# Layer 2 of a four-layer backbone: border columns of the preceding norm first, modulation tiles redistributed, two norms in blocks of 512 columns

**Profiler page.** How to read it: one execution, slowest core, us unless ns; L and a number is a source line. 1 busy time by engine, 2 the same in 40 slices (tenths; PEclk the granted TensorE clock), 3 DMA queues, 4 the chain that set the end, 5 groups by cost and what they waited for, 6 DMA issues and landing times.

```text
span 2768.6 us, 28573 instructions; the slowest of 8 cores (2738.7 to 2768.6 us)
## 1 busy us (share of the span) xinstructions
PE 2330.0 (84%) x10056; PEld 1020.3 (37%) x10260; DVE 1669.5 (60%) x2076; ACT 1282.7 (46%) x1176; POOL 82.5 (3%) x153
## 2 busy tenths in 40 slices
PE   0798769999999999999999946989899944457995
PEld 0233323444444444444444412434344411123442
DVE  4699976634722665663466647767766658754124
ACT  1699935430422432652053246312655558865202
POOL 0000000000000000000000000000000000000000
PEclk9999977999999999999999978999999967788997
DMA  9610283666644232275675412555574311022442
GB/s 271 207 23 16 48 272 76 153 145 151 175 107 76 47 60 46 53 163 128 152 168 114 77 31 54 130 146 132 135 147 82 68 31 31 4 54 49 77 76 77
DMA packets 60924, 280.33 MB, mean 101 GB/s; under 512 B 13936, under 2 KB 14064, under 8 KB 40048
## 3 DMA queue, kind: packets, MB, share of 16 engines
q0 software_dynamic: 28624, 147.40, 30.2%
q1 hardware_dynamic: 32160, 131.09, 13.9%
HBM read 413.21 MB, written 12.65 MB: 154 GB/s over the span
## 4 chain that ended last, share of the span: by engine, by line
PE 60%; DVE 14%; issue 9%; ACT 9%; DMA 6%; SPq 2%; DVEq 0%; ACTq 0%; POOLq 0%
PE ps L528 58%; DMA arena<-wmodT 4%; PE ps L540 2%; ACT arena L867 1%; DVE arena L1301 1%; DVE arena L1307 1%; DVE arena L1185 1%; DMA arena<-xT 1%; DVE arena L1437 1%; ACT arena L879 1%; DVE arena L1268 1%; SPq L1997 1%; DVE arena L1562 1%; SPq L1975 1%; DVE arena L1549 1%
## 5 line engine op out<-in xcount | busy, mean ns | idle before, releaser
L528 PE MATMUL ps<-arena 128*128 128x512 bf16 x9436 | 2164.2, 388 | 335.5 <-ACT arena L1021 93.6
L528 PEld LDWEIGHTS ps<-arena 128*128 128x128 bf16 x9632 | 948.7, 99 | 1544.8 <-issue 508.7
L913 ACT ACTIVATE arena<-ps,arena 128x1024 bf16<-128x1024 f32 x224 | 247.4, 1110 | 308.1 <-PE ps L528 269.6
L1185 DVE SCALAR_TENSOR_TENSOR arena<-arena 128x1024 f32<-128x1024 f32 x192 | 232.2, 1220 | 230.9 <-DMA arena<-wmodT 230.8
L835 ACT ACTIVATE arena<-arena 128x1024 bf16<-128x1024 f32 x112 | 117.4, 1049 | 522.9 <-DVE arena L1268 522.9
L1268 DVE SCALAR_TENSOR_TENSOR arena<-ps,arena 128x1024 f32<-128x1024 f32 x112 | 142.9, 1282 | 340.5 <-PE ps L528 338.7
L1340 DVE TENSOR_TENSOR arena<-arena 128x1024 bf16<-128x1024 bf16 x224 | 152.5, 689 | 241.6 <-ACT arena L913 241.4
L867 ACT ACTIVATE arena<-arena 128x1024 bf16<-128x1024 f32 x88 | 104.0, 1231 | 92.8 <-DVE arena L1307 92.6
L1968 POOL DMA_DIRECT2D arena<-wstream x136 | 72.4, 533 | 2490.6 <-PE ps L528 2457.6
L834 ACT ACTIVATE arena<-arena 128x1024 bf16<-128x1024 f32 x56 | 59.0, 1054 | 187.2 <-DVE arena L1268 186.9
L879 ACT ACTIVATE arena<-arena 128x1024 f32<-128x1024 f32 x104 | 126.3, 1232 | 32.4 <-DVE arena L1307 32.2
(11 more groups left out here) (170 smaller groups left out, 1202.9 us busy)
## 6 DMA issues: line engine op xcount, KB each, us to landing
arena<-wstream POOLq DMA_DIRECT2D x136, 1024.0 KB, 9.6
arena<-wmodT SPq DMA_DIRECT2D x148, 512.0 KB, 5.5
arena<-wmodT SPq DMA_DIRECT2D x11, 2048.0 KB, 16.5
arena<-xT SPq DMA_DIRECT2D x8, 1024.0 KB, 27.8
xsp<-arena SPq DMA_DIRECT2D x8, 1024.0 KB, 28.1
arena<-xsp SPq DMA_DIRECT2D x8, 1024.0 KB, 12.3
yT<-arena SPq DMA_DIRECT2D x8, 512.0 KB, 3.4
arena<-wgates POOLq DMA_DIRECT2D x2, 1024.0 KB, 12.7
```

The costliest lines, as they stand in the source:

```text
L528: ins = e.matmul(PS[p][:, b], lhsT=ws[i], rhs=xs[i][:, b], start=(i == 0), stop=(i == n - 1))
L913: e.activation(out=HID[j], in_=PS[bank['up', l, h, j]], func=AF.Relu, bias=V('b1', l * 32 + j)).then_inc(*relu.up((l, h, j)))
L1185: e.scalar_tensor_tensor(out=wm, in0=wm, scalar=1.0, in1=SB, op0=ALU.mult, op1=ALU.mult, accum_out=MODL[l][:, n:n + 1]).then_inc(*modp.up( ...
```

**Timings so far.**

| what | before |
| --- | --- |
| median of 3 runs | 2759.61 us |
| the profiled execution: its time / span of its slowest core | 2770.11 / 2768.6 us |
| TensorE matmuls busy (share of the span) | 2330.0 us (84%) |
| VectorE / ScalarE busy | 1669.5 us (60%) / 1282.7 us (46%) |
| chain that ended last | PE 60%, DVE 14%, issue 9%, ACT 9%, DMA 6% |
| mod_tile reductions, L1185: x192, mean of one, idle before them | 1220 ns; 230.9 us, of it 230.8 us for the DMA of wmodT |
| norm passes, L1301 and L1307: x112 each, mean of one | 1217 and 1216 ns |
| TensorE's granted clock, 1620 to 1640 / 1640 to 1660 / 1680 to 1700 us | 0.50 / 0.72 / 0.70 |
| VectorE busy, 1740 to 1760 / 1760 to 1780 / 1780 to 1830 us | 18.61 of 20 / 17.76 of 20 / 19.96 of 50 us |

**Reference program.**

```python
def pool_mixer(x, w, scale):        # layer 2; windows 2, 4, 8, 16 by groups of 256 channels
    ...
    d = (jnp.concatenate(pooled, axis=-1) - xf).astype(x.dtype)
    y = jnp.einsum('btgc,gcd->btgd', d.reshape(bsz, T, N_POOL_GROUPS, POOL_GROUP), w)
    return y.reshape(bsz, T, D_MODEL) * scale

def trunk(x, cond, h0_all, p):
    for i in range(DEPTH):
        mod = jax.nn.silu(cond) @ p['w_mod'][i] + p['b_mod'][i]
        sh1, sc1, g1, sh2, sc2, g2 = jnp.split(mod[:, None, :], 6, axis=-1)
        h = x * (1 + sc1) + sh1
        ...                          # out = the layer's mixer of h
        x = layer_norm(ALPHA * x + g1 * out, p['ln_g'][i, 0], p['ln_b'][i, 0])
        h = x * (1 + sc2) + sh2
        f = squared_relu_mlp(h, p['mlp_w1'][i], p['mlp_b1'][i], p['mlp_w2'][i], p['mlp_b2'][i])
        x = layer_norm(ALPHA * x + g2 * f, p['ln_g'][i, 1], p['ln_b'][i, 1])
```

**Patch.** Norm (3, 0) first subtracts and multiplies only its last 8 columns, for all eight tiles in two operations; the border takes these columns with scale and shift folded into one activation for each tile. The norm's other columns are treated in twelve steps after the z additions of the out products (four subtractions stand in the border's own code), and its scaling on ScalarE goes beside the half-1 up products. Norms (4, 1) and (6, 0) are treated as two blocks of 512 columns, and the first four up products after them take the first block for all four units, then the second. Layer 3's modulation columns: 12 tiles instead of 17 beside layer 2's half-1 up products, and five beside its half-0 down products; the sums of columns 16 to 48 follow after those.

```diff
-    _w3 = [4, 7, 10, 13] + list(range(15, 28))
+    _w3 = [5, 8, 11, 14, 16, 18, 20, 21, 23, 24, 26, 27]
...
-                            (('w1', 0), _w1)):
+                            (('w1', 0), _w1), (('w2', 0), range(5) if _l == 3 else ())):
...
-            _tail('w1', 13 + 5 * _c + _d, (_w, _c))
+            _tail('w1', (14, 18, 23)[_c] + _d, (_w, _c))
...
+    def blocks_of(ln, h):
+        if (ln, h) == (3, 0):
+            return (slice(0, HT - 8),)
+        return (slice(0, 512), slice(512, 1024)) if (ln, h) in ((4, 1), (6, 0)) else (slice(0, HT),)
...
+        def four_by_blocks(l, h, g):                         # TensorE, in mlp for q == 0
+            ps = [pair() for _ in range(4)]
+            for jj in range(4):
+                claim(ps[jj], (relu, (l, h, jj)))
+                bank['up', l, h, jj] = ps[jj]
+            for b in blocks_of(2 * l, h):
+                for jj in range(4):
+                    for k in range(C):
+                        e.wait_ge(*h_mod.at((2 * l, h, k, b.start)))
+                        ins = e.matmul(PS[ps[jj]][:, b], lhsT=w8(g, jj)[k], rhs=H[k][:, half(h)][:, b], start=(k == 0),
+                                       stop=(k == 7))
+                    if b.start:
+                        ins.then_inc(*mm.up(('up', l, h, jj)))
...
                 if (l, h) == (2, 1) and j < 16 and j % 2 == 0:      # ScalarE, up
+                    steps(first_x, 1)
                     pool_first(j // 2)
...
-                if (18 <= j <= 25 if l == 0 else 1 <= j <= 8) and rest is not None:
+                if (18 <= j <= 25 if l == 0 or (l, h) == (2, 1) else 1 <= j <= 8) and rest is not None:
                     steps(rest, 1)
...
-            run_out(side)                                     # ScalarE, pool_border
+            steps(side, 2)
+            e.wait_ge(*derv.at(('B', 1)))
+            e.wait_ge(*xn.at(('end', 1)))
             for c in range(C):
-                e.wait_ge(*hx.at((3, 0, c)))
-                ins = e.activation(out=he[:, c, 0:8], in_=X[c][:, HT - 8:HT], func=AF.Identity, bias=modcol(2, 0, c),
-                                   scale=der(2, 'op1', c))
+                ins = e.activation(out=he[:, c, 0:8], in_=X[c][:, HT - 8:HT], func=AF.Identity, bias=der(1, 'gb2', c),
+                                   scale=der(1, 'ga2', c))
...
+            for b in blocks_of(ln, h):                        # VectorE, norm
+                for c in range(C):
+                    xa = X[c][:, half(h)][:, b]
+                    ...
+                    e.tensor_tensor(out=xa, in0=xa, in1=MEAN[:, b], op=ALU.subtract).then_inc(*xn.up((ln, h, c, 0, b.start)))
+                    yield
+                e.wait_ge(*rstd.at((ln, h)))
+                for c in range(C):
+                    ...
+                    e.tensor_tensor(out=xa, in0=xa, in1=RSTD[:, b], op=ALU.mult).then_inc(*xn.up((ln, h, c, 1, b.start)))
+                    xn.same((ln, h, c), (ln, h, c, 1, b.start))
+                    yield
...
                     z_add(ln, h, mo)                          # VectorE, out_proj
+                    if l == 2:
+                        steps(side, (1, 1, 1, 1, 1, 2, 2, 3)[mo])
...
-            mod_sum(l + 1, 16, 48)                            # VectorE, mlp, between up and down of half 0
-            derive_branch(l + 1)
-            derive_h(l + 1)
-            derive_x(l + 1)
+            if l < 2:
+                derive_rest(l + 1)
             for mo in range(C):
                 z_sum(2 * l + 1, 0, mo)
...
+                    mods_in(3, ('w2', 0, mo))
+            if l == 2:
+                derive_rest(3)
             return norm(2 * l + 1, 0)
...
+            steps(side, 1)                                    # VectorE, pool_border
+            for c in range(C):
+                e.wait_ge(*zsq.at((3, 0, c)))
+            e.tensor_tensor(out=XEND, in0=XEND, in1=MEAN[:, HT - 8:HT].unsqueeze(1).broadcast_to([P, C, 8]),
+                            op=ALU.subtract).then_inc(*xn.up(('end', 0)))
+            steps(side, 2)
+            e.wait_ge(*rstd.at((3, 0)))
+            e.wait_ge(*xn.at(('end', 0)))
+            e.tensor_tensor(out=XEND, in0=XEND, in1=RSTD[:, HT - 8:HT].unsqueeze(1).broadcast_to([P, C, 8]),
+                            op=ALU.mult).then_inc(*xn.up(('end', 1)))
+            steps(side, 2)
             he, n = segs(HE, 24), 8 * 24
             e.wait_ge(*hpool.at('border'))
```

More of the change, by code:

```diff
@@ L357, in build @@
     HE, PAE, PBE = (f32(POOL_LO + 64 * PW + i * 768, 8 * 24) for i in range(3))
+    XEND = f32(X_LO, C * T).rearrange("p (c t) -> p c t", t=T)[:, :, HT - 8:HT]
     HALL, XALL = b16(H_LO, C * T).rearrange("p (c t) -> p c t", t=T), f32(H_LO, C * HT).rearrange("p (c t) -> p c t", t=HT)
@@ L640, in mlp @@
                     g = take('k8', 'mlp_w1', l)
-                    for jj in range(4):
+                    by_blocks = q == 0 and len(blocks_of(2 * l, h)) == 2
+                    if by_blocks:
+                        four_by_blocks(l, h, g)
+                    for jj in range(0 if by_blocks else 4):
                         j = q * 4 + jj
@@ L864, in norm @@
                 e.wait_ge(*derv.at(('A', l) if first else ('B', l)))
[L865 to L870, removed]
+                for b in blocks_of(ln, h):
+                    for c in range(C):
+                        e.wait_ge(*xn.at((ln, h, c, 1, b.start)))
+                        e.activation(out=H[c][:, half(h)][:, b], in_=X[c][:, half(h)][:, b], func=AF.Identity,
+                                     bias=der(l, 'gb1' if first else 'gb2', c),
+                                     scale=der(l, 'ga1' if first else 'ga2', c)).then_inc(*h_mod.up((ln, h, c, b.start)))
+                        h_mod.same((ln, h, c), (ln, h, c, b.start))
+                        yield
             if norm_x(ln, h):
@@ L899, in out_proj, with up @@
             if l == 2:
-                steps(norms[0], 10)
+                steps(norms[0], 18)
                 norms.append(None)
             return norms
-        def up(l, h, rest, fresh):
+        def up(l, h, rest, fresh, first_x=None):
             for j in range(NJ):
@@ L973, in tail_step, with mlp @@
                 {'rec': rec_out, 'copy': conv_copy, 'gate': gate_tanh, 'decay': decays, 'root': roots}[what](1, c)
-        def mlp(l, norms):
+        def mlp(l, norms, first_x):
             if l == DEPTH - 1:
-                steps(norms[0], 10)
+                steps(norms[0], 18)
                 up(l, 0, norms[0], None)
@@ L981, in mlp @@
                 return None
-            up(l, 1, norms[0], norms[1])
+            up(l, 1, norms[0], norms[1], first_x if l == 2 else None)
             run_out(norms[0])
@@ L1144, in scalar @@
             h_mod.same((-1, 1, c), (-1, 0, c))
-        side = None
+        side = first_x = None
         for l in range(DEPTH):
@@ L1157, in scalar @@
                 pool_border(side)
-                side = None
+                first_x, side = side, None
             else:
@@ L1178, in scalar @@
             norms = out_proj(l, side)
-            side = mlp(l, norms)
+            side = mlp(l, norms, first_x)
     def vector(e):
@@ L1256, in derive_second, with derive_rest @@
             e.tensor_tensor(out=der(l, 'gb2', 0, 8), in0=der(l, 'tmp', 0, 8), in1=sh1n, op=ALU.add).then_inc(*derv.up(('B', l)))
+        def derive_rest(l):
+            mod_sum(l, 16, 48)
+            derive_branch(l)
+            derive_h(l)
+            derive_x(l)
         def z_add(ln, h, mo):
@@ L1295, in norm @@
             yield
[L1296 to L1308, removed]
+            for b in blocks_of(ln, h):
+                for c in range(C):
+                    xa = X[c][:, half(h)][:, b]
+                    e.wait_ge(*zsq.at((ln, h, c)))
+                    if summed(ln, h):
+                        e.wait_ge(*acc.at((ln, h, 7, 's')))
+                    e.tensor_tensor(out=xa, in0=xa, in1=MEAN[:, b], op=ALU.subtract).then_inc(*xn.up((ln, h, c, 0, b.start)))
+                    yield
+                e.wait_ge(*rstd.at((ln, h)))
+                for c in range(C):
+                    xa = X[c][:, half(h)][:, b]
+                    e.wait_ge(*xn.at((ln, h, c, 0, b.start)))
+                    e.tensor_tensor(out=xa, in0=xa, in1=RSTD[:, b], op=ALU.mult).then_inc(*xn.up((ln, h, c, 1, b.start)))
+                    xn.same((ln, h, c), (ln, h, c, 1, b.start))
+                    yield
         def z_sum(ln, h, mo):
@@ L1317, in steps, with out_proj @@
                 next(part, None)
-        def out_proj(l):
+        def out_proj(l, side):
             ln, norms = 2 * l, []
@@ L1403, in mlp @@
             derive_op1(l + 1)
-            if norm_h(2 * l + 1):
-                derive_second(l)
+            derive_second(l)
             side = norm(2 * l + 1, 1)
@@ L1803, in pool_block, with pool_border @@
                                    in1=h3[:, :, 8:264], op0=ALU.mult, op1=ALU.subtract).then_inc(*pooled.up(('b', c, b)))
```

(13 more changed lines are left out.)

**Effect.** Faster: a run takes 0.74% less time than it did.

The changed kernel takes 2742.8 us, the median of 20 runs (lowest 2723.97), against 2761.82 us for the kernel before, also of 20 (lowest 2752.42): a ratio of 0.9926, with a 95% interval of 0.9897 to 0.9956. That is some 20 us less, 12 to 28 by the interval. In 13 of the 20 runs two or more of cores 0 to 3 show a lower mean clock than the others and set the time (the ratio leaves out the three slowest of these and the runs like them before); the other seven took 2724.0 to 2728.6 us.

What follows compares the result with a forecast made beforehand. TensorE was taken to bound layer 2, with idle gaps to shorten: 16.5 - 2 + 7 + 9 - 1 = 29.5 us off 2759.6, about 2730 us, 8 in 10 between 2717 and 2747.

Steps and rivals of the forecast that it cites:

- Border first: Gap before layer 2's out products: first product about 16.5 us sooner; twelve passes moved between the z additions charged 2 us.
- Two norms by halves: The two exposed norms, 15.92 us of idle TensorE each: first matmul about 5 us sooner, 3.5 us gained each, 7 together.
- The clock of 0.50: Low granted clock in the gap at the two exposed norms; may take back one of about 4 us.
- Tiles: Layer 2's first down product waits 10.7 us for VectorE's squares; twelve tiles instead of 17 give 9 us back.
- the five late ones: Five later modulation tiles stand beside down products of 14 us each: 1 us charged.
- The strongest way to a slower end: Passes delay z additions 13.8 us, tiles' wait moves, late tiles hold layer 3's scans: over 40 us back, 2772; slower 0.03.

**Why the prediction was right in its sum, and where it was not.**

The main cause of the measured gain is that the out products of layer 2 no longer wait for the whole norm, since the pooling's border columns, which they do wait for, are formed from the norm's last 8 columns treated first: the gap before them fell from 29.0 to 12.4 us (median of the cores), and with the twelve remaining passes put back ahead of the border it was 25.6 us again and the program 10.4 us longer. From the end of that norm's statistics to its own end the program became 28.7 us shorter. With this part of the change alone it was 18.9 us shorter; the move of the modulation tiles added to that took 5.5 more, the blocks of 512 columns added last 4.3. The order matters: with the blocks added first they took 8.2 and the tiles 1.6, and differences of 2 us are within what the cores of one execution differ.

- **Border first.** The prediction had the out products start 16.5 us sooner, and charged 2 us for the twelve passes put between the z additions. Measured: 16.6, and 1.4 to 1.8. It had the new gap end 11.6 us after the statistics, and it is 12.4; the old one, read as 28.2, is 29.0 on the median core, since on the core that was read the last column sums took 1.86 us where others took 1.02. VectorE had the room: its eight z additions take 1.28 us each in a stretch of 28 us that is a chain through ScalarE and TensorE. The passes cost 13.1 us where TensorE waits and 1.9 us there.
- **Two norms by halves.** The prediction had 3.5 us from each. This is the step that failed in its mechanism. Both gaps fell by 5.2 us, as forecast ("about 5"), and in layer 3 4.0 us remained. In layer 2, beside the moved tiles, nothing did: with the norm whole the stretch from its statistics to the down products' end took 207.6 us, by halves 209.2. The pooling chain on VectorE begins its last operation 101.3 us behind the statistics either way, and the relu of unit 20 stands behind it in ScalarE's program; TensorE came 4 us sooner and waited 3.95 us there. The pooling itself waits for the first two relus, and the first came 1.2 us later by halves, not sooner. (With the tiles at their old places the same two norms took 217.7 and 215.2 us.) The prediction followed the first four units and stopped, without asking what the next fixed point of the schedule was, though it had read that VectorE was nearly full there (18.6 of 20 us). The clock of 0.50 that it named is that of the gap before the out products; in the gap before the up products, 1672 to 1688 us, it was 0.59.
- **What halves cost VectorE.** The earlier start rests on it: the 512-column operations measure 681 ns against 1216 for 1024, start to start 0.6 us against 1.14. The Trainium skill, "VectorE: DVE Perf Modes", in its section on the TRN2 errata, states (N + 151) / 0.96 ns for a fp32 tensor_tensor addition of N columns; an estimate by it is 691 and 1224 ns for the subtractions and products here, and the trace agrees within 1.5%.
- **Tiles.** The prediction had 9 us back from twelve tiles instead of 17 beside the half-1 up products, and charged 1 us for the five late ones. The first figure holds only without the blocks: 201.7 to 191.6 us, 10.2 us off. Beside the blocks, where TensorE waits for the pooling anyway, it was 6.0. The charge was too small: the five late tiles, beside the half-0 down products, cost some 2.6 us in TensorE's waits for late z additions; the medians of that stretch differ by 3.6 to 5.0 us, but vary too much between cores to show the rest. Two reasons. The prediction weighed a 1.2 us reduction against 14 us of down products, but the tiles stand ahead of z additions in VectorE's program, which was already busy for 42.0 of 50 us there (from 2130 us on in the kernel before), and three of TensorE's waits there are now 0.85 us each. And the 10.7 us wait for squares that it set out to remove was read on the slowest core, with 206.2 us in that stretch, where the median core had 200.8. It took VectorE's wait to be 7.6 us for each transfer; with five transfers left out and the places kept, VectorE still waited 16 to 24 us, so the number of transfers was not the whole of it.
- **The sum: 29.5 us, 2730 us.** That 28.7 us came so near is partly luck. Part by part, in the order above, the border gave 18.9 us for a forecast of 14.5, the tiles 5.5 for 8, the blocks 4.3 for 7. The border's excess lies in the stretch of the half-0 up and down products, where TensorE's wait for its weights fell from 6.9 to 2.4 us, a term that the prediction does not have. The median of 20 runs fell by only 19 us, to 2742.8, inside the range; the seven runs in which no core has a lower clock took 2724.0 to 2728.6 us. What was lost in the others can lie ahead of all that the change touches, as one profile shows, that of the kernel with 17 tiles put back beside the up products: cores 2 and 3 end the norm's statistics at 1635.3 and 1638.6 us, the other six between 1592.0 and 1603.0, and from there all eight take 1116.4 to 1126.8. These are some of its cores:

```profile
core 2: 2751.8 us, clock 0.932
core 3: 2765.2 us, clock 0.929
core 4: 2711.3 us, clock 0.947
```

- **The strongest way to a slower end** was that the passes delay the z additions by their full 13.8 us, that the tiles' wait only moves and that the late tiles stop layer 3's scans, over 40 us in all. The passes cost under 2 us and the late tiles some 2.6.

**What to carry to other kernels.**

Where a serial norm stands before a product that needs only a few of its columns, treat those columns first and let the rest run beside the product, but look where the engine that does the rest has room: here the twelve passes cost 13.1 us ahead of the product and 1.9 us beside it. Before an engine is started earlier, find the next fixed point that another engine sets (here a pooling chain 101.3 us behind the statistics) and what that point waits for in turn (here the first relu, which came 1.2 us later though its product started 5.2 us sooner); an earlier start that stays ahead of that point is a wait later. What one part of a change is worth depends on the others: by the medians the blocks gave 8.2 us with the tiles at their old places and 4.3 with them moved. And read a wait on all cores: the 10.7 us that the slowest core waited for its squares were 5.3 us on its neighbour.

**What the runs showed of the hardware that was not expected.**

The mean clock of two neighbouring cores can be lower than that of the others in an execution, and not always of the same two (0 and 1 here, 2 and 3 in the profile with the tiles put back): in the kernel before, cores 0 and 1 had a granted clock of 0.77 between 350 and 500 us, where cores 2 to 7 had 0.89 to 0.92, and in the changed kernel's profile all eight had 0.89 to 0.91. One row of core 0 and one of core 2, kernel before (the columns are busy times of PE, PEld, DVE, ACT and POOL, the clock, DMA share and GB/s):

```profile
350.00:500.00 150.00, 128.74 (x466) 52.35 (x476) 105.79 (x127) 67.43 (x63) 2.12 (x4) 0.77 0.55 160
...
350.00:500.00 150.00, 126.80 (x550) 55.14 (x551) 113.76 (x139) 72.12 (x68) 2.65 (x5) 0.91 0.61 178
```

In the same 150 us the first got 466 matmuls done and the second 550 (a few records can be missing). It lies ahead of all that the change touches; what causes it no run here tells.
